# 24 of 40 mixer weight chunks cut as half depth by 512 columns, with activations stationary and outputs by token

### Which function is being tuned?

```python
proj = rmsnorm(x, g_mix) @ w_in          # lru_x, lru_gate, q, k, v, f_logit, gate_lru, gate_fox
y_lru = (rg_lru(conv(lru_x)) * gelu(lru_gate))
y_fox = forgetting_attention(q, k, v, cumsum(log_sigmoid(f_logit + b_f)))   # 16 heads of 64
merged = (sigmoid(gate_lru) * (y_lru @ w_lru_out)
          + sigmoid(gate_fox) * (y_fox @ w_fox_out))
x = x + merged @ w_o
h = rmsnorm(x, g_ffn)
# 32 experts, top 4, each with gate_up 1024x2048 and down 1024x1024
x = x + moe_ffn(h, w_router, b_router, w_gate_up, b_gate_up, w_down, b_down)
return rmsnorm(x, g_final)
```

### Which lines change?

The groups V, GL (gate_lru), GF (gate_fox), W_lru_out, W_fox_out and W_o are loaded as half the depth (4 tiles of 128) by 512 columns, still 1 MB a chunk. In their matmuls the activations are the stationary side (128 x 128) and the weights the moving one (512 columns), so the output lies by token, 128 tokens to a bank, and one output needs two chunks. For W_o the two chunks of the upper depth come first for both column halves. The gates and the merged result lie by token too, so the merged result is transposed on TensorE (16 transposes), and its hi and lo parts are made from PSUM. The residual, the squares, the transposes of x2 and the router go by halves of 512 columns. The loads of the expert biases move from GpSimd's queue to the sync engine's, and `ones` and `tri` are made earlier.

```diff
+WIDE = [C_V, C_GL, C_GF, C_WL, C_WF, C_WO]
+HK = KT // 2
...
+            if g in WIDE:
+                w_half, k_half = wide_part(c)
+                col += 2 * CC * w_half - (c - g) * CC
+                return w[k_half * HK * P:(k_half + 1) * HK * P, col:col + 2 * CC].rearrange("(k p) n -> p k n", p=P)
...
-            for q in range(1, ALL_PIECES):
+            load_expert_piece(1)
+            for i in range(4):
+                sp.dma_start(bgu_raw[i * N_EXP:(i + 1) * N_EXP, :].rearrange("e (q n) -> e q n", q=2),
...
+            for q in range(2, ALL_PIECES):
                 load_expert_piece(q)
...
+            def merged_hi(b):
+                act.wait_ge(m_psum, b + 1)
+                act.activation(y_hi[:, 2 * b:2 * b + 2, :].rearrange("p a b -> p (a b)"), acc[b // 2][b % 2][:, :],
+                               ACT.Identity).then_inc(m_hi_ready, 1)
+
+            for c in (C_WF + 2, C_WF + 3, C_WO):
+                split(c)
+            merged_hi(0)
+            merged_hi(1)
+            split(C_WO + 1)
+            split(C_WO + 2)
+            merged_hi(2)
+            merged_hi(3)
+            split(C_WO + 3)
...
+            split_lower(C_WF + 3)
+            split_lower(C_WO)
+            merged_lo(0)
+            merged_lo(1)
+            merge_fox(2)
+            merge_fox(3)
             split_lower(C_WO + 1)
+            split_lower(C_WO + 2)
+            merged_lo(2)
+            merged_lo(3)
+            split_lower(C_WO + 3)
...
+            def wide_chunk(c, between=None):
+                g = c // 4 * 4
+                w_half, k_half = wide_part(c)
+                a_hi, a_lo = (y_hi, y_lo) if g in (C_WL, C_WO) else (hT_hi, hT_lo)
+                hi, lo = wide_w(w_hi[c % 2]), wide_w(w_lo[c % 2])
+                banks = (ga, gb) if g == C_WO and w_half else pj
+                pe.wait_ge(hi_ready, c + 1)
+                pe.wait_ge(lo_dve_ready, c + 1)
+                for t in range(TT):
+                    if k_half == 0 and banks is pj:
+                        free_pj(c + t)
+                    for m in range(HK):
+                        k = k_half * HK + m
+                        if t == 0 and m == HK // 2:
+                            pe.wait_ge(lo_pool_ready, c + 1)
+                        if g == C_WO and w_half == 0 and t == 0 and m % 2 == 0:
+                            pe.wait_ge(m_hi_ready, k // 2 + 1)
+                            pe.wait_ge(m_lo_ready, k // 2 + 1)
+                        for n, (x_, w) in enumerate(((a_hi, hi), (a_hi, lo), (a_lo, hi))):
+                            last = mm(banks[t][:, :], x_[:, k, t * P:(t + 1) * P], w[:, m, :], start=(k == 0 and n == 0),
+                                      stop=(k == KT - 1 and n == 2))
+                    if t == 0:
+                        if k_half:
+                            last.then_inc(half_done, 1)
+                        if between is not None:
+                            between()
+                last.then_inc(chunk_done, 1)
...
-            for c in range(C_WF, C_WF + 4):
+            for c in range(C_WF, C_WF + 3):
                 chunk(c)
...
+            turn_merged(0)
+            chunk(C_WF + 3)
+            chunk(C_WO)
+            turn_merged(1)
...
+            chunk(C_WO + 1)
+            chunk(C_WO + 2)
+            wide_chunk(C_WO + 3, lambda: (turn_x2(0, 0), turn_x2(1, 0)))
+            turn_x2(0, 1)
...
+            route(0)
+            turn_x2(1, 1)
...
+            last = route(1)
             last.then_inc(router_psum, 1)
```

More of the change, by code:

```diff
@@ L46, with wide_part @@
 F_COL = 5120
+WIDE = [C_V, C_GL, C_GF, C_WL, C_WF, C_WO]
+HK = KT // 2
+def wide_part(c):
+    g = c // 4 * 4
+    return ((c - g) % 2, (c - g) // 2) if g == C_WO else ((c - g) // 2, (c - g) % 2)
 assert MIX_CHUNKS % MIX_RING == 0
@@ L159, in hybrid_block, with by_token, wide_w @@
         a_sq = flat(GL)[:, 0:2048].rearrange("p (j s) -> p j s", j=KT)
-        mg = XC
-        tmp = GL[:, 0:2, :]
+        def by_token(t):
+            return flat(t)[:, 0:TT * D].rearrange("p (t d) -> p t d", t=TT)
+        mg, gl_gate, gf_gate = by_token(XC), by_token(GL), by_token(GF)
+        tmp = [flat(GL)[:, 0:512], flat(GL)[:, 512:1024]]
+        def wide_w(t):
+            return flat(t).rearrange("p (k n) -> p k n", k=HK)
         x2 = alias("x2", [P, TT, D], F32, hh_at)
@@ L201, in hybrid_block @@
         pos = flat(GL)[:, 1792:1792 + TT * N_EXP].rearrange("p (t e) -> p t e", t=TT)
-        sq = [flat(GL)[:, 0:CC], flat(GL)[:, CC:2 * CC]]
+        sq = [flat(GL)[:, 0:512], Y]
         g4 = alias("g4", [4, 2 * P], F32, lg_at)
@@ L223, in hybrid_block @@
         gp_step, act_step, dve_step = sem("gp_step"), sem("act_step"), sem("dve_step")
-        chunk_done = sem("chunk_done")
+        chunk_done, half_done = sem("chunk_done"), sem("half_done")
         hi_ready, lo_dve_ready, lo_pool_ready = sem("hi_ready"), sem("lo_dve_ready"), sem("lo_pool_ready")
@@ L227, in hybrid_block @@
         hT32_ready, hT_hi_ready, hT_lo_ready = sem("hT32_ready"), sem("hT_hi_ready"), sem("hT_lo_ready")
+        m_psum = sem("m_psum")
         y_hi_ready, y_lo_ready, o_hi_ready, o_lo_ready, m_hi_ready, m_lo_ready = (
@@ L261, in hybrid_block, with wait_out @@
             sem(n) for n in ("sumsq3", "sum3_ready", "rms3", "final_ready", "out_stored"))
+        def wait_out(engine, o):
+            if o // 4 * 4 in WIDE and o % 2 == 0:
+                engine.wait_ge(half_done, 2 * WIDE.index(o // 4 * 4) + o % 4 // 2 + 1)
+            elif o == C_WO + 1:
+                engine.wait_ge(chunk_done, C_WO + 3)
+            else:
+                engine.wait_ge(chunk_done, o + 1)
         block = ctx.enter_context(nc.Block())
@@ L328, in _ @@
                     sp.wait_ge(lo_pool_ready, c - MIX_RING + 1)
-                sp.dma_start(mix[c % MIX_RING].rearrange("p (k n) -> p k n", k=KT),
+                sp.dma_start(mix[c % MIX_RING].rearrange("p (k n) -> p k n", k=HK if c // 4 * 4 in WIDE else KT),
                              mixer_chunk_src(c)).then_inc(mix_loaded[c % MIX_RING], 16)
-            for q in range(1, ALL_PIECES):
+            load_expert_piece(1)
+            for i in range(4):
+                sp.dma_start(bgu_raw[i * N_EXP:(i + 1) * N_EXP, :].rearrange("e (q n) -> e q n", q=2),
+                             b_gate_up.rearrange("e (q h n) -> h e q n", q=2, h=2)[i // 2]).then_inc(late_loaded, 16)
+            for i in range(4):
+                sp.dma_start(bdn_raw[i * N_EXP:(i + 1) * N_EXP, :], b_down[:, i // 2 * 512:(i // 2 + 1) * 512]).then_inc(late_loaded, 16)
+            for q in range(2, ALL_PIECES):
                 load_expert_piece(q)
@@ L391, in _ @@
                    allow_small_or_imprecise_dtypes=True).then_inc(iota_ready, 1)
+            g.memset(ones, 1.0).then_inc(ones_ready, 1)
+            g.wait_ge(ones_ready, 1)
+            g.affine_select(out=tri, in_=ones, compare_op=ALU.is_gt, fill=0.0, base=0,
+                            pattern=[[1, P]], channel_multiplier=-1).then_inc(tri_ready, 1)
             def split_upper(c):
@@ L405, in _ @@
                 split_upper(c)
[L406 to L415, removed]
             for c in range(34, MIX_CHUNKS):
@@ L446, in evac @@
                 g, j = c // 4 * 4, c % 4
-                act.wait_ge(chunk_done, c + 1)
+                wait_out(act, c)
                 src = pj[c % 2][:, :].rearrange("p (a s) -> p a s", a=2)
-                if g == C_V:
-                    dst = V[:, :, j * CC:(j + 1) * CC]
+                if g in WIDE:
+                    src = pj[c % 2][:, :]
+                    dst = {C_V: V[:, :, :], C_GL: gl_gate, C_GF: gf_gate}[g][:, j % 2, j // 2 * 512:(j // 2 + 1) * 512]
                 elif g == C_LRU:
@@ L453, in evac @@
                 else:
-                    dst = {C_K: K, C_Q: Q, C_LG: LG, C_GL: GL, C_GF: GF}[g][:, 2 * j:2 * j + 2, :]
+                    dst = {C_K: K, C_Q: Q, C_LG: LG}[g][:, 2 * j:2 * j + 2, :]
                 act.activation(dst, src, ACT.Identity).then_inc(act_evac, 1)
@@ L462, in split, with first_half @@
                                ACT.Identity).then_inc(hi_ready, 1)
+            def first_half(c):
+                return c // 4 * 4 in WIDE and c % 2 == 0
             def after_chunk(c):
@@ L466, in after_chunk @@
                     split(c + 2)
-                if c < C_WL:
+                if c < C_WL and not first_half(c):
                     evac(c)
@@ L507, in _ @@
                                        bias=stat[:, 8 + n:9 + n], accum_out=stat[:, 12 + n:13 + n]).then_inc(exp_ready, 1)
+                if s >= 1 and C_V - 1 + s < C_WL and first_half(C_V - 1 + s):
+                    evac(C_V - 1 + s)
                 if s % 2 == 0 and s >= 4:
@@ L536, in _ @@
             act.wait_ge(y_lo_ready, 1)
[L537 to L564, removed]
@@ new lines, in _, with square @@
+            split(C_WO + 3)
+            act.wait_ge(late_loaded, 128)
+            act.wait_ge(rest_row_ready, 4)
```

(155 more changed lines are left out.)

### Where does the old version spend its time?

How to read it: one execution, slowest core, us unless ns; L and a number is a source line. 1 busy time by engine, 2 the same in 40 slices (tenths; PEclk the granted TensorE clock), 3 DMA queues, 4 the chain that set the end, 5 groups by cost and what they waited for, 6 DMA issues and landing times.

```text
span 1243.5 us, 14761 instructions
## 1 busy us (share of the span) xinstructions
PE 1166.3 (94%) x6454; PEld 609.2 (49%) x6454; DVE 359.4 (29%) x623; ACT 253.7 (20%) x411; POOL 135.5 (11%) x80
## 2 busy tenths in 40 slices
PE   4989899999999999999999999999999999999985
PEld 4989799999633333433333343333333333333321
DVE  5875878655310101121010111111010101010101
ACT  3535656634210100110000010100000000000002
POOL 5434332564000000000000000000000000000000
PEclk8989999999999999999999999999999999999998
DMA  9844354577999999999999999999999999999993
GB/s 253 277 125 152 103 169 135 205 239 311 391 430 426 427 428 428 427 428 426 427 429 427 427 428 427 428 427 427 427 428 427 429 428 426 428 427 428 428 426 138
DMA packets 73642, 449.84 MB, mean 362 GB/s; under 512 B 6876, under 2 KB 47912, under 8 KB 48872
## 3 DMA queue, kind: packets, MB, share of 16 engines
q1 hardware_dynamic: 72920, 447.03, 88.0%
q0 software_dynamic: 656, 1.84, 0.5%
HBM read 447.80 MB, written 1.05 MB: 361 GB/s over the span
## 4 chain that ended last, share of the span: by engine, by line
PE 62%; DMA 31%; ACT 2%; DVE 2%; issue 1%; POOL 1%; SPq 0%; DVEq 0%; ACTq 0%
DMA slot<-in_w_gate_up 30%; PE pj L1213 20%; PE pj L1058 16%; PE gb L1237 11%; PE gb L1200 3%; PE pt L1244 2%; PE s L1244 2%; PE pj L1225 1%; PE ga L1200 1%; ACT w_hi L461 1%; PE gb L1230 1%; PE pj L1206 1%; DMA mix<-in_w_in 1%; PE s L1100 1%; DVE w_lo L678 1%
## 5 line engine op out<-in xcount | busy, mean ns | idle before, releaser
L1213 PE MATMUL pj<-slot,GL 128*64 128x512 f32 x2048 | 453.6, 595 | 31.0 <-DMA slot<-in_w_gate_up 30.9
L1213 PEld LDWEIGHTS pj<-slot,GL 128*64 128x64 f32 x2048 | 141.2, 137 | 326.8 <-issue 263.5
L946 DVE TENSOR_SCALAR x_sb<-pj 128x512 f32<-128x512 f32 x32 | 22.1, 691 | 730.5 <-PE pj L1213 730.5
L1237 PE MATMUL gb<-slot,x_sb 128*64 128x512 f32 x1024 | 227.5, 597 | 0.0
L1058 PE MATMUL pj<-hT_hi,w_hi 128*128 128x256 f32 x448 | 130.5, 291 | 16.5 <-DVE hT_lo L683 8.8
L1237 PEld LDWEIGHTS gb<-slot,x_sb 128*64 128x64 f32 x1024 | 70.8, 137 | 136.4 <-issue 136.4
L396 POOL TENSOR_TENSOR w_lo<-mix,w_hi 128x1024 fp32r<-128x1024 f32 x40 | 113.5, 2838 | 169.7 <-ACT w_hi L461 169.7
L1058 PE MATMUL pj<-hT_hi,w_lo 128*128 128x256 f32 x448 | 128.5, 287 | 0.0
L1058 PE MATMUL pj<-hT_lo,w_hi 128*128 128x256 f32 x448 | 126.8, 283 | 0.0
L585 ACT ACTIVATE x_sb<-x_sb 128x512 f32<-128x512 f32 x32 | 20.2, 630 | 512.9 <-DVE x_sb L946 512.9
L425 POOL DMA_DIRECT2D slot<-in_g_final x1 | 0.6, 579 | 870.7 <-PE pj L1213 870.7
(11 more groups left out here) (278 smaller groups left out, 1052.1 us busy)
## 6 DMA issues: line engine op xcount, KB each, us to landing
slot<-in_w_gate_up SPq DMA_DIRECT2D x128, 2048.0 KB, 44.8
slot<-in_w_down SPq DMA_DIRECT2D x63, 2048.0 KB, 43.8
mix<-in_w_in SPq DMA_DIRECT2D x28, 1024.0 KB, 6.2
mix<-in_w_lru_out SPq DMA_DIRECT2D x4, 1024.0 KB, 5.1
mix<-in_w_fox_out SPq DMA_DIRECT2D x4, 1024.0 KB, 5.9
mix<-in_w_o SPq DMA_DIRECT2D x4, 1024.0 KB, 5.1
slot<-in_w_down SPq DMA_DIRECT2D x2, 1024.0 KB, 46.8
x_sb<-in_x SPq DMA_DIRECT2D x2, 512.0 KB, 4.4
```

The lines of the kernel that those rows point to most:

```text
L946: v.tensor_scalar(gate, pj[0][:, :], LIMIT, None, ALU.min).then_inc(gate_ready, 1)
L1213: last = mm(pj[q // 2][h:h + SLOTS, :], hg[:, c, i, :], w[:, q * 512:(q + 1) * 512], start=False, stop=(c == GU_CHUNKS - 1))
L1237: last = mm(gb[h:h + SLOTS, :], actT[:, f % 4, f // 4, :], w[:, a * D + q * 512:a * D + (q + 1) * 512], start=False, stop=(f == KT - 1))
```

### What were the times without the change?

| | before |
|---|---|
| time, median of 3 (lowest to highest) | 1245.69 us (1244.3 to 1246.22) |
| the profiled execution's own time | 1245.32 us |
| its span in the profile | 1243.5 us |
| PE / DVE / ACT / POOL busy, share of the span | 94% / 29% / 20% / 11% |
| chain that ended last: PE / DMA | 62% / 31% |
| moved by DMA | 449.84 MB |

### What was predicted before the run?

TensorE was taken to bound the mixer, then DMA the experts. Savings of 13.5 us less 2.0, 0.6, 1, 1.5 and 1.5 were given as 7 to 8.5 us, with 1238 us predicted, range 1232 to 1243.5.

### Did it help?

Change in run time: -0.22%.

The changed kernel took 1241.91 us (median of 13 executions, 1240.48 to 1243.22) where the kernel before took 1244.63 us (13 executions on the same chips, 1243.46 to 1246.22). The ratio is 0.9978, with a 95% interval of 0.997 to 0.9987: 2.7 us faster, and not the 6.6 us of the forecast. The profiled execution took 1243.22 us, the slowest of the 13, with a span of 1241.5 us, 2.0 us less than the span before.

A forecast was written before the change was run, and what follows sets the result against it.

The forecast's parts named there:

- TensorE bounds the mixer, DMA the experts: TensorE is busy all 60 us between 180 and 240 us in the mixer; DMA is fully busy with the experts, 428 GB/s.
- Time off the mixer's end moves the whole stream, nearly one for one: The expert stream waits for mixer slots and TensorE's first piece use (24.4 us), so it moves with the mixer's end.
- The tail behind the last chunk goes by halves, about 0.6 us longer: Behind the mixer's last chunk, work goes by halves of 512 columns, costing about 0.6 us.
- Wide matmuls at 217 ns, 5.2 us a chunk: In the mixer, 24 wide matmuls at the experts' rate save 0.48 us for each of 24 chunks, 11.5 us.
- New stalls of 1 us, and 1.5 us for the split loop: Merged hi and lo parts queue with splits through PSUM, about 1 us; the ScalarE-VectorE split loop binds late chunks, about 1.5 us.
- the way to 1254 us: Evacuations hold ScalarE's queue, splits come late, each wide chunk waits 0.7 us: about 1254 us; chance of slower 0.06.
- the terms for it (13.5 - 2.0 - 1 - 1.5 - 1.5): Mixer terms: 13.5 us saved by wide chunks, less transposes 2.0, PSUM stalls 1, split loop 1.5, VectorE among the heads 1.5.
- The transposes of the merged result, 2.0 us: The 16 added transposes on TensorE cost 2.0 us, at 0.50 us for four.
- The sum: Whole kernel: 13.5 - 2.0 - 0.6 - 1 - 1.5 - 1.5, given as some 7 to 8.5 us saved.

### Why was the prediction wrong?

The prediction was 1238 us, 6.6 us less than the kernel before takes here; the change brought 2.7 us, 1244.63 to 1241.91. The direction was right and the size was not. The main cause: the mixer got 6.8 us shorter, but neither of the two things that let the stream of expert weights run came that much sooner. The fifth expert piece, which needs a slot of the mixer, went out 1.7 us later than before (289.8 against 288.2 us), and the first expert, which frees the first slot for use again, began only 2.2 us sooner (322.1 against 324.3 us). With eight dummy matmuls in a wait behind the mixer, which brought the first expert forward, the changed kernel took 1241.59 us; with two slots freed earlier, which brought the fifth piece forward, 1241.95; with both edits 1237.18, against 1241.26 for the changed kernel on that chip.

- **"TensorE bounds the mixer, DMA the experts": right.** In both kernels DMA moves 428 GB/s with the experts.
- **"Time off the mixer's end moves the whole stream, nearly one for one": the step that failed.** The stream has two conditions, that its slots are filled and that the first of them is used again, and its end follows the later one. In the changed kernel the slots are filled late: the load of the fifth piece waited 16.1 us for the lower parts of the merged result, 10.1 us before, while DMA moved 3 GB/s. Reckoned from the first changed chunk it went out 177.8 us behind, where it had been 174.9. The change itself did that, since the merged result now lies by token and passes through transposes first. In two traces this condition held alone: DMA had no hole afterwards, and the last gate_up piece was used 921.7 us behind the issue of the fifth piece. In the first trace of the changed kernel it was 922.2 us, so there an earlier first expert could have given only 0.5 us more.
- **"The tail behind the last chunk goes by halves, about 0.6 us longer": failed too.** From the end of the last chunk to the first expert it was 12.3 us before, and in two traces of the changed kernel 18.2 and 15.3 us, so 5.9 and 3.0 us longer. With four dummy matmuls in a wait of 0.9 us, and two slots freed earlier, TensorE's clock stayed at its upper level and it was 14.1 us. So the clock's fall to 1.2 GHz, which lasted 10.1 and 3.6 us, cost 4.1 and 1.2 us. The 14.1 - 12.3 = 1.8 us that are left go with the order of the router: its products, which the old kernel had partly placed between chunks, now came in two groups of 16 instructions, the first of them in the way of the last transposes. With that group cut in two 0.8 of the 1.8 us came back in the trace; the other 1.0 was not tried. The prediction counted the pieces of the tail and left out the clock.
- **"Wide matmuls at 217 ns, 5.2 us a chunk": too low.** They took 5.53 us, 230 ns each, and 5.62 us late, so 0.16 to 0.3 us less than a narrow chunk instead of 0.48. The 217 ns came from the experts' matmuls, whose stationary side has 64 columns; here it has 128. The Trainium skill, in the page "TensorE: Matmul & The Clock Gate", section "Step-by-step: what each phase is for", gives N/2.4 + 2.5, some 216 ns for 512 columns; the experts' rows agree, the wide chunks are 14 ns above it. Why they are was not tried.
- **"New stalls of 1 us, and 1.5 us for the split loop": not there.** TensorE was idle 3.9 us between 240 and 300 us before and not at all after. Nor was there a trace of the way to 1254 us, on which each wide chunk waits 0.7 us. Two errors thus cancelled, which is luck: chunks dearer than forecast by 0.3 to 0.4 us each, and stalls that vanished. From the first changed chunk to the end of the last one the mixer took 198.7 us before and 191.9 us in all six traces with the change, 6.8 us less, where the terms for it (13.5 - 2.0 - 1 - 1.5 - 1.5) made 7.5.
- **The transposes of the merged result, 2.0 us: right.** Twice 0.87 us.
- **The sum.** Its terms as written make 6.9 us, the lower end of "7 to 8.5".

With both conditions helped, the kernel took 1237.18 us and came out near the 1238 forecast. That does not make the forecast right: it takes two edits that the change does not have.

On the clock, the Trainium skill's page "TensorE: Matmul & The Clock Gate", Part 1, has a table of two states, 2.4 GHz when TensorE has been busy and 1.2 GHz when it has been idle. The traces agree on the two levels. They add that TensorE counted as busy for 3.1 of the 4 us from 304 to 308 us and the clock fell all the same, with transposes, products of 32 columns and one wait of 0.9 us ahead of it, while 4 dummies of 128 columns in that wait held it at full speed. So did the router's own products of 32 columns with one dummy in that place.

What stays open: how much of the median's 2.7 us each part makes. Between the two points that single traces can be compared at, the first changed chunk and the first matmul on the last gate_up piece, the two traces of the changed kernel are 0.7 and 1.2 us shorter than the one trace of the kernel before. The rest lies at the start and behind the last weights, where executions differ by up to 3.5 and by 1.6 us, and what the change did there is not shown. With both edits this stretch is 3.6 us shorter than in the second trace of the changed kernel, which agrees with the 4.1 us of the medians. Open too is what the two slots are worth alone: nothing by the median, but 2.2 us of this stretch in a trace with the short fall of the clock. And no kernel held the clock without also placing other work in the wait.

### What carries over to other kernels?

When the work behind a stretch is regrouped, ask what TensorE's clock will see there: a lump of tiny matmuls with a wait of under 1 us in it cost 1 to 4 us here, and four dummy matmuls in the wait took that back. Where a stream through a ring of slots sets the end, write down both conditions, when the ring is filled and when its first slot is used again, and look at what the change does to each. Where they lie close together, as here within 0.5 us in one trace, an edit that moves only one of them is worth no more than that, and an edit that measures nothing alone may be half of a gain. And look at more than one trace: here executions of one kernel differed by 3 us in the length of the tail.

### What did the runs show of the hardware?

- The granted clock fell from 2.4 to 1.2 GHz behind 0.9 us of waiting among matmuls of 32 columns, without a long idle time. It did so in three of three traces with that wait, for 10.1, 3.6 and 3.4 us, and in none of three with the wait filled. At 1.2 GHz the same 12 dummies took 2.72 us for 1.42.
- A matmul of 512 moving columns took 230 to 234 ns with 128 stationary columns, and the experts' 217 ns with 64 stationary columns; a matmul of 256 columns took 119 ns. Twice the width saved 3% of the chunk, 5% late in the mixer, and not the 8% that the experts' rate promised.
